# Finer interleaving of the sliding-window attention pairs with the expert rows, and a score bank for each head

**Trace summary.** One profiled execution on the slowest core, in us unless ns is written; L12 is line 12 of the kernel. 1 busy time (PEld: TensorE's weight loads), 2 busy tenths in 40 slices (PEclk: granted clock), 3 DMA queues, 4 the chain that ended last, 5 costly groups with the idle time before them and its releaser, 6 DMA issues.

```text
span 3210.9 us, 30888 instructions
## 1 busy us (share of the span) xinstructions
PE 2407.8 (75%) x9176; PEld 1076.9 (34%) x9176; DVE 2332.6 (73%) x5657; ACT 641.2 (20%) x2154; POOL 1947.3 (61%) x2079
## 2 busy tenths in 40 slices
PE   8956878888777767766767767877677677777777
PEld 6733434435222423233322332333232222222211
DVE  2358878778777778778777777767787777777774
ACT  2221322222202212121221221212121111011110
POOL 0017666666667565656567656556667666666675
PEclk9968999999999888889899979888889999999999
DMA  5369999999999899999999999999999999999999
GB/s 154 105 197 393 384 399 390 397 397 395 393 406 406 320 366 375 392 337 368 373 393 407 396 327 387 364 372 331 387 379 406 407 406 406 406 406 404 384 408 361
DMA packets 411091, 1178.68 MB, mean 367 GB/s; under 512 B 36656, under 2 KB 139056, under 8 KB 410928
## 3 DMA queue, kind: packets, MB, share of 16 engines
q0 software_dynamic: 294912, 1073.87, 86.2%
q1 hardware_dynamic: 116016, 102.85, 10.3%
HBM read 1172.38 MB, written 4.19 MB: 366 GB/s over the span
## 4 chain that ended last, share of the span: by engine, by line
PE 33%; DMA 26%; DVE 22%; issue 9%; POOL 8%; ACT 2%; DVEq 0%; ACTq 0%; SPq 0%; POOLq 0%
DMA u_ring<-in_peer_u,expert 20%; PE acc L905 12%; DVE u_ring L1224 8%; PE qk_bank L722 7%; DMA v_ring<-in_peer_v,row_expert 6%; POOL v_ring L448 4%; POOL u_ring L448 4%; PE vo_bank L729 2%; DVE x_cur L1220 1%; PE vo_bank L851 1%; PE t_bank L840 1%; PE vo_bank L879 1%; DVE h L1232 1%; DVE top L1141 1%; PE z_bank L773 1%
## 5 line engine op out<-in xcount | busy, mean ns | idle before, releaser
L905 PE MATMUL acc<-v_ring,weight 128*32 128x512 f32 x4096 | 1433.1, 668 | 395.9 <-DMA v_ring<-in_peer_v,row_expert 326.8
L1224 DVE CUSTOM_DVE_ANT_0 u_ring<-u_ring,x_cur 128x1024 f32<-128x1024 f32 x1024 | 1225.0, 1217 | 440.9 <-DMA u_ring<-in_peer_u,expert 426.4
L448 POOL DMA_INDIRECT v_ring<-in_peer_v,row_expert x1024 | 974.4, 952 | 721.9 <-PE acc L905 461.2
L448 POOL DMA_INDIRECT u_ring<-in_peer_u,expert x1024 | 969.7, 947 | 528.4 <-issue 268.1
L905 PEld LDWEIGHTS acc<-v_ring,weight 128*32 128x32 f32 x4096 | 325.6, 117 | 1320.5 <-DMA v_ring<-in_peer_v,row_expert 709.5
L722 PE MATMUL qk_bank<-peer_xT,w_pq 128*128 128x256 f32 x1024 | 229.5, 383 | 0.7 <-ACT peer_xT L490 0.7
L621 ACT ACTIVATE weight<-row_mask,row_coef 128x32 f32<-128x32 f32 x1024 | 223.9, 306 | 2.1
L722 PEld LDWEIGHTS qk_bank<-peer_xT,w_pq 128*128 128x128 f32 x1024 | 194.4, 192 | 26.8 <-ACT peer_xT L490 1.1
L604 ACT ACTIVATE gelu_exp<-g 128x16 f32<-128x16 f32 x64 | 13.6, 212 | 941.6 <-DVE g L1241 941.5
L1232 DVE TENSOR_TENSOR h<-acc,h 128x512 f32<-128x512 f32 x128 | 82.2, 683 | 70.7 <-PE acc L905 70.7
L887 PE MATMUL t_bank<-octet_is,coef_rep 128*128 128x16 f32 x128 | 25.7, 277 | 123.4 <-DVE coef_rep L1256 123.4
(11 more groups left out here) (187 smaller groups left out, 2524.0 us busy)
## 6 DMA issues: line engine op xcount, KB each, us to landing
w_pq<-in_peer_w_query SPq DMA_DIRECT2D x32, 1024.0 KB, 16.5
u_ring<-in_peer_u,expert POOLq DMA_INDIRECT x1024, 12.8
v_ring<-in_peer_v,row_expert POOLq DMA_INDIRECT x1024, 12.8
w_queries<-in_sb_w_qkv SPq DMA_DIRECT2D x16, 512.0 KB, 8.3
w_k<-in_sb_w_qkv SPq DMA_DIRECT2D x16, 512.0 KB, 9.5
w_v<-in_sb_w_qkv SPq DMA_DIRECT2D x16, 512.0 KB, 8.1
wo<-in_sb_w_o SPq DMA_DIRECT2D x16, 512.0 KB, 5.7
w_queries<-in_sw_w_qkv SPq DMA_DIRECT2D x4, 2048.0 KB, 38.3
```

What stands on the lines that cost most here:

```text
L448: pool.indirect_dma_start(ring[:, slot, :], None, table.rearrange("l e d -> (l e) d"), bass.IndirectOffsetOnAxis(ap=rows, axis=0), element ...
L905: ins = pe.matmul(acc[c][g * GROUP_ROWS:(g + 1) * GROUP_ROWS, :], weight[:, octet_of(k), :], v_ring[:, k % SLOTS, c * BANK:(c + 1) * BANK] ...
L1224: dve.tensor_tensor_reduce(row, row, x_cur[:], 1.0, 0.0, ALU.mult, ALU.add, hid[:, n % 2, k:k + 1]).then_inc(u_slots_free, 1)
```

**Starting point.**

| What | Before |
| --- | --- |
| Median time | 3208.03 us |
| Profiled execution, its span | 3212.76 us, 3210.9 us |
| TensorE (matmul), VectorE, ScalarE, GpSimd busy | 75%, 73%, 20%, 61% |
| Gathers (the software queue) | 1073.87 MB, 86.2% of 16 DMA engines |
| DMA mean over the span | 367 GB/s |
| GB/s from 240 to 880 us (eight of 40 slices, layer 0's pairs) | 393 384 399 390 397 397 395 393 |
| GB/s from 1040 to 1680 us (p = 2) | 320 366 375 392 337 368 373 393 |
| GB/s from 1760 to 2400 us (p = 3) | 396 327 387 364 372 331 387 379 |
| GB/s from 2480 us on (no pairs) | 407 406 406 406 406 404 384 408 361 |

**Computes.**

```python
def sliding_window_attention(x, w_qkv, q_gain, k_gain, sinks, w_o):   # layer 1
    q, k, v = split(x @ w_qkv)              # 16 query heads, 4 key/value heads of 64
    q, k = rmsnorm(q, q_gain), rmsnorm(k, k_gain)      # by head
    scores = einsum(q, band(k)) * HEAD_DIM ** -0.5 - slopes * dist   # a window of 128
    m = maximum(max(scores), sink); p = exp(scores - m)
    probs = p / (sum(p) + exp(sink - m))
    return einsum(probs, band(v)) @ w_o

def peer(x, w_query, sub_keys, expert_u, expert_v):    # after the attention of each layer
    q = (xt @ w_query).reshape(T, 8, 2, 128)
    sc = einsum(q, sub_keys)                # 8 heads, 2 x 128 keys
    ...                                     # top 16 of each half, then of their 256 sums
    expert = i1 * 128 + i2; gate = softmax(cand_s)
    h = einsum('cd,chkd->chk', xc, expert_u[expert])
    coef = gate * gelu(h)
    return einsum('chk,chkd->cd', coef, expert_v[expert])
```

**Patch.** On TensorE, `project1` is cut in its k, v and q parts. In layer 1's pair slots, the first of the parts (k, or q where the slot has no k and v) comes before the coefficients (`rows`), unless the slot before held a pair. `score_head` is cut in three, with v tiles between them, in all slots of the second and last branch below (those of layer 0's pairs keep it whole). The groups of v tiles become smaller: a slot with a pair, keys and values and a head had the groups 2, 4, 2, 2, 2, 2, 2 and has 2, 2, 2, 1, 2, 1, 1, 2, 1, 1, 1. ScalarE takes the square root (`root1`) between the two parts of its PEER copies, before the copy of the queries. The second head of a pair scores into `qk_bank`, not into the bank of the first.

```diff
         v_sets = [v_tok, u_ring[:, 0, 2 * NS:3 * NS].rearrange("p (t c) -> p t c", c=P)]
         o_banks = {0: x_cur[:, 0:NS], 1: o_part}
         z_banks = {0: [z_own[:], acc[0][:]], 1: [z_own[:]] * 2}
+        sw_banks = [z_own, qk_bank]
         t_banks = {0: [t_own[:], acc[1][:]], 1: [t_own[:]] * 2}
 
 
...
                     copy_o1(p, i, a)
 
 
-            def copy_scores(head):
+            def copy_keysT(head):
 
                 act.wait_ge(keysT_done, head + 1)
                 act.activation(keysT[:].rearrange("p a b -> p (a b)"), vo_bank[:, 0:2 * P],
                                ACT.Copy).then_inc(keysT_ready, 1)
+
+            def copy_pq(head):
+
                 act.wait_ge(pq_done, head * 2 + 2 + CREDIT)
                 act.activation(pqT[:].rearrange("p a s -> p (a s)"), qk_bank[:], ACT.Copy).then_inc(pqT_ready, 1)
                 act.wait_ge(score_done, head + 1)
                 act.wait_ge(tops_ready, head * NT)
                 act.activation(scores[:].rearrange("p t a n -> p (t a n)"), vo_bank[:], ACT.Copy).then_inc(scores_ready, 1)
+
+            def copy_scores(head):
+                copy_keysT(head)
+                copy_pq(head)
 
             def unit_gate(n):
 
...
                     gates0(p, i, 0)
                 elif i is not None:
                     copy_proj1(p, i)
-                if head is not None:
+                    if head is not None:
+                        copy_keysT(head)
+                    root1(p, i)
+                    if head is not None:
+                        copy_pq(head)
+                if head is not None and (i is None or p == 1):
                     copy_scores(head)
                 if i is not None and p == 1:
                     gates0(p, i, 1)
...
                     copy_o0(p, i, 0)
                     copy_attnT0(p, i, 2)
                 elif i is not None:
-                    root1(p, i)
                     copy_headT1(p, i)
                     exp1(p, i, 0)
                     exp1(p, i, 1)
...
                 ins.then_inc(o_done, 1)
 
 
-            def project1(p, i):
+            def project_k1(p, i):
+                pe.wait_ge(wkv_landed, 32 * (KV_PAIRS * (p % 2) + i // GROUP + 1))
+                project(qk_bank[:, NS:2 * NS], w_k, attn_xT).then_inc(kv_done, 1)
+
+            def project_v1(p, i):
+                project(vo_bank, w_v, attn_xT).then_inc(kv_done, 1)
+
+            def project_q1(p, i):
                 j = i // GROUP
-                if i % GROUP == 0:
-                    pe.wait_ge(wkv_landed, 32 * (KV_PAIRS * (p % 2) + j + 1))
-                    project(qk_bank[:, NS:2 * NS], w_k, attn_xT).then_inc(kv_done, 1)
-                    project(vo_bank, w_v, attn_xT).then_inc(kv_done, 1)
                 pe.wait_ge(wq_landed, 16 * (KV_PAIRS * (p % 2) + j + 1))
 
                 heads = w_queries[:].rearrange("p k (a g c) -> p k a g c", a=2, g=GROUP)
...
                 rows = slice(a * DH, (a + 1) * DH)
                 if a == 0:
                     pe.wait_ge(headT_ready, i + (PAIRS * (p % 2) + 1))
-                else:
-                    pe.wait_ge(swz_read, i * 2 + (2 * PAIRS * (p % 2) + 1))
                 for n in range(NT):
                     c = P if p % 2 == 0 and n == 0 else 0
-                    ins = pe.matmul(z_own[:, n * WIN + c:(n + 1) * WIN], qT[rows, n * P:(n + 1) * P],
+                    ins = pe.matmul(sw_banks[a][:, n * WIN + c:(n + 1) * WIN], qT[rows, n * P:(n + 1) * P],
                                     kT_win[rows, j, n * P + c:n * P + WIN], start=True, stop=True)
                 ins.then_inc(swz_done, 1)
 
...
                 peer_query(0)
                 peer_query(1)
                 peer_scores(head)
+
+            def start_score(head):
+                keys_T(head)
+                peer_query(0)
 
             def peer_query(half):
                 project_T(qk_bank[:, half * NS:(half + 1) * NS], w_pq[:, :, half * P:(half + 1) * P],
...
                     pe.wait_ge(xT_ready, 2 * NT * (2 * s + 3))
                 if p < STAGES and j == TURN_SLOT + 1:
                     pe.wait_ge(xT_ready, 2 * NT * (2 * p + 2))
+
+                if before is None:
+                    if i is None and head is not None:
+                        start_score(head)
+                    elif i is not None and p > 1 and i % GROUP == 0:
+                        project_k1(p, i)
+                    elif i is not None and p > 1:
+                        project_q1(p, i)
                 rows(n)
                 v_rows(0, 2)
                 if before is not None:
                     pe.wait_ge(h_added, NT * (PAIRS * p + before) + 2 + CREDIT)
                 if i is None:
-                    v_rows(2, 4)
                     if head is not None:
-                        score_head(head)
+                        if before is not None:
+                            start_score(head)
+                        v_rows(2, 4)
+                        peer_query(1)
+                        v_rows(4, 5)
+                        peer_scores(head)
+                        v_rows(5, 6)
                         pe.wait_ge(scores_ready, head + 1)
-                    v_rows(4, 6)
+                    else:
+                        v_rows(2, 6)
                     if p < STAGES and (s and j == NORM_SLOT or j == TURN_SLOT):
                         pe.wait_ge(row_expert_ready, n + 1)
                         pe.wait_ge(row_coef_ready, n)
...
                     output(p, i, 1, [qk_bank[:], vo_bank[:]])
                     v_rows(14, TOPK)
                 else:
-                    project1(p, i)
-                    v_rows(2, 6)
+                    if i % GROUP == 0:
+                        project_v1(p, i)
+                        v_rows(2, 4)
+                        project_q1(p, i)
+                    elif before is not None:
+                        project_q1(p, i)
+                        v_rows(2, 4)
+                    else:
+                        v_rows(2, 4)
+                    v_rows(4, 6)
                     if head is not None:
                         pe.wait_ge(q_copied, i + (PAIRS * (p % 2) + 1))
-                        score_head(head)
+                        start_score(head)
+                        v_rows(6, 7)
+                        peer_query(1)
+                        v_rows(7, 9)
+                        peer_scores(head)
+                    else:
+                        v_rows(6, 9)
                     pe.wait_ge(row_expert_ready, n + 1)
                     pe.wait_ge(row_coef_ready, n)
+                    v_rows(9, 10)
                     transpose_heads1(p, i)
-                    v_rows(6, 8)
+                    v_rows(10, 11)
                     z1(p, i, 0)
                     z1(p, i, 1)
-                    v_rows(8, 10)
+                    v_rows(11, 13)
                     transpose1(p, i, 0)
+                    v_rows(13, 14)
                     if head is not None:
                         pe.wait_ge(scores_ready, head + 1)
                     apply1(p, i, 0)
+                    v_rows(14, 15)
                     transpose1(p, i, 1)
-                    v_rows(10, 12)
+                    v_rows(15, TOPK)
                     apply1(p, i, 1)
-                    v_rows(12, 14)
                     output(p, i, 0, [z_own[:], t_own[:]])
                     output(p, i, 1, [qk_bank[:], vo_bank[:]])
-                    v_rows(14, TOPK)
 
             for n in range(ALL_UNITS):
                 slot(n)
...
                 j = i // GROUP
                 hd = i + (GROUP * j + GROUP * a)
                 slope, sink = neg_slope[:, hd:hd + 1], sink_b[:, hd:hd + 1]
-                z = z_own[:].rearrange("p (n w) -> p n w", n=NT)
+                z = sw_banks[a][:].rearrange("p (n w) -> p n w", n=NT)
                 base = 2 * PAIRS * (p % 2) + a + 1
                 dve.sem_clear(dve_step)
                 dve.wait_ge(swz_done, i * 2 + base)
```

**Estimate beforehand.** TensorE's order inside layer 1's pair slots was taken as the bound. Gains of 16 us (slots with keys), 20 (other pair slots with head), 6 (pairs without head) and 4 (ordinary slots) sum to 46: 3162 us, range 3118 to 3196.

**Effect.** The kernel now needs 1.6% less time.

The changed kernel takes 3160.02 us (median of 4 runs, 3153.59 to 3161.68) against 3209.27 us before in the same comparison: a ratio of 0.9835, 95% interval 0.9819 to 0.9851, about 49 us. The profiled span fell from 3210.9 to 3151.7 us, the share of TensorE's granted clock rose from 0.914 to 0.945.

The account below looks back on a forecast made before the run.

Parts of the forecast that it names:

- What bounds the pair slots: Layer 1's pair slots: TensorE's long blocks free v tiles late, stopping gathers; splitting them takes a full slot to 55 us.
- the forecast's floor of 47.6: Slot with pair, keys, values and head: its bytes at 409 GB/s would need 47.6 us, against 59.15 us taken.
- The wait for the square root is on the path: VectorE in eight slots: root ahead of the query copy removes 42.9 us of waiting, up to 9.2 us each.
- The price of small groups: TensorE, slot with keys: a group costs the same whatever its size; eleven for seven adds 7.7 us.
- The strongest counterforce: All 16 pair slots: smaller groups delay transposes and scores VectorE awaits, some 2 us each, giving 3240 us; slower 0.06.
- The step that failed: Ordinary slots, DMA nearly full: the scoring there gives about 4 us; eight pairs without a head about 6.
- 16 + 20 + 6 + 4: Gains in us: four full slots, four other head slots with a pair, eight pairs without a head, scoring in ordinary slots.
- the term of the pairs without a head: The eight pair slots without a head: about 6 us gained in all.
- that of the slots without a pair: Scoring in ordinary slots, where the DMA is nearly full: about 4 us gained in all.
- The terms of 20, 6 and 4: Head slots with a pair but no keys, some 5 us each; pairs without a head; scoring in ordinary slots.

**Why the prediction was right in its time and wrong in where the time came from.**

A stage has 16 slots, 0 to 15. Slots 2, 3, 5, 6, 8, 9, 11 and 12 hold a pair; of these 2 and 8 also keys, values and a head, 6 and 12 also a head. Slots 4 and 10 hold a head alone, each behind a pair slot without one. Slot times are those between VectorE's copies into `x_cur`, as means of both stages with layer 1's pairs; "in four" is their sum over both slots and both stages.

**The main cause.** One path of kernels gives the sum: before 3210 us (3209.3 to 3211.3 in the three comparisons); square root ahead of the query copy, 3181.8 (-28); projections in parts, own bank and cut scoring of slots without a pair beside it, 3180.9 (-1); a new end of the pair slot, which takes all 16 v tiles before the output projection instead of 14, five of them in one group right behind the scores of q and k, with all in front of these scores as before, 3141.2 (-40); then, with the small groups and the cut scoring in the front of the pair slots (eleven tiles ahead of these scores, not eight), the changed kernel, 3160.0 (+19). Two parts make the gain, the root's place and the end of the pair slots; the finer cut of the front gives back 19 us. Sizes depend on the order: putting back the root alone cost 14 us, putting back the end alone 12.5 us. The front and the end, each as before or new, make four kernels, all with the root's new place and the parted projections (us; slots as means):

| Front, end | Kernel | 2, 8 | 6, 12 | 3, 9 | 5, 11 | 4, 10 |
| --- | --- | --- | --- | --- | --- | --- |
| before, before | 3180.9 | 44.7 | 53.4 | 51.0 | 42.7 | 49.9 |
| new, before | 3172.5 | 49.6 | 52.5 | 51.6 | 42.8 | 45.1 |
| before, new | 3141.2 | 44.7 | 49.6 | 49.5 | 42.7 | 44.5 |
| new, new (the change) | 3160.0 | 49.5 | 49.1 | 49.9 | 43.3 | 43.4 |

The new front always costs slots 2 and 8 some 5 us each. What it gives in slots 4 and 10 the new end gives as well: beside the end as before the front gains 8 us in all, beside the new end it loses 19.

**What bounds the pair slots: in the slots with keys TensorE's long blocks were the smaller reason.** The forecast was that v tiles come free too late in these slots while TensorE runs projections and a whole head in long blocks, and that splitting the blocks helps. That gathers waited is so: GpSimd stood 71.0 us before v tiles that were not free in the four slots with keys and values. But with the square root moved alone, and the blocks whole, this fell to 41.2 us, and the slots from 53.1 to 46.7 us. The parts of the projections (with the own bank) brought 2 us a slot more. With the head's scoring still in one block and the v groups behind it as before, these slots moved 397 to 404 GB/s and took 44.7 us, less than the forecast's floor of 47.6, which came from the longer stretch of 59.15 us between TensorE's slot starts. Cutting that block and the groups finer made them 49.5 us. Moving v tiles earlier paid in the other slots, as the table shows. The last stage, which has no pairs, took 647 us either way.

**The wait for the square root is on the path: right, but its slots were not looked at.** The forecast took its 42.9 us over eight slots as one sum, and gave the four head slots with a pair but no keys more (5 us each) than the four with keys (4 us each). VectorE's wait was 8.9 to 9.2 us in each slot with keys and values, and 0.6 to 2.3 us in each of the others. With the root moved alone the former kind (slots 2 and 8) fell from 53.1 to 46.7 us, the latter (6 and 12) stayed at 53.4 to 53.5. Beside the rest of the change the root's place was worth only 14 us, since in the slots with keys the wait for the scores of q and k grew in its stead, from 8.4 to 36.0 us in four. A longest wait of 9.2 us beside a mean of 42.9 / 8 = 5.4 us had said that it was uneven.

**The price of small groups: right in kind.** The forecast took 1.92 us for every further group, whatever its size, 7.7 us in a slot with keys. TensorE's time on v tiles in the two stages rose from 689 to 779 us; in the slots with keys and values, where seven groups became eleven, from 14.1 to 20.4 us, 6.3 us each. TensorE's whole busy time in one of them rose from 39.35 to 43.25 us, 3.9 us, where the forecast had 7.7 less 4 for a higher clock (granted 0.84 before, 0.94 after). But the slot's time follows the next point, not this sum: with the front as before and the new end, TensorE's time on v tiles there was 16.5 us, with both as before 11.9, and the slots took 44.7 us either way. This is how the price shows in slot 2 of p = 2 after the change, on TensorE's timeline (one tile, two, one, each for itself):

```profile
1065.95 1.90 PE L922 MATMUL acc<-v_ring,weight 128*32 128x512 f32 x4
1067.78 3.72 PE L734 MATMUL qk_bank<-peer_xT,w_pq 128*128 128x256 f32 x16
1071.43 1.92 PE L922 MATMUL acc<-v_ring,weight 128*32 128x512 f32 x8
1073.28 1.16 PE L896 MATMUL vo_bank<-keysT,pqT 128*128 128x128 f32 x8
1074.37 1.90 PE L922 MATMUL acc<-v_ring,weight 128*32 128x512 f32 x4
1076.21 0.66 PE L831 MATMUL t_bank<-ident,work 128*128 128x128 f32 x4
```

The Trainium skill, page "TensorE: Matmul & The Clock Gate", section "Part 3: Packing small matmuls — row/col tiling", has matmuls that fill only a part of the array run together in one span when they go to different column groups; by that rule a group of one to four tiles costs the same, and this trace agrees, 1.90 us for one and 1.92 for two.

**The strongest counterforce was named, and it was at work.** The way to a slower kernel was that the small groups put off the scores of q and k that VectorE waits for, some 2 us a slot in all 16 pair slots. In slot 2 of p = 2 VectorE now waits 9.1 us for them, as long as it had waited for the root; with the front put back it is 4.06 us:

```profile
1079.58 0.35 DVE L1179 SCALAR_TENSOR_TENSOR work<-dist,neg_slope,z_bank 128x128 f32<-128x128 f32 x1 [9.15 <-PE qk_bank L841]
```

```profile
1080.69 0.35 DVE L1172 SCALAR_TENSOR_TENSOR work<-dist,neg_slope,z_bank 128x128 f32<-128x128 f32 x1 [4.06 <-PE qk_bank L841]
```

For both heads of the pair, in four slots, these waits are 36.0 us in the changed kernel and 16.3 with its front put back; the slots took 49.5 and 44.7 us. So slots 2 and 8 gained 3.6 us each (forecast: 4): 6.4 from the root, 2.0 beside it from the rest in front of the scoring, less 4.8 by the finer front. The effect was half-seen: it sits in four slots with some 5 us each, not in 16 with 2.

**The step that failed: slots behind a pair slot.** The forecast gave about 4 us to all slots without a pair together, for the cut of their own scoring, and 6 us to the pairs without a head. The latter gained nothing (slots 3 and 9 -0.6 us each, 5 and 11 +0.6), but slots 4 and 10, which hold a head's scoring and no pair and stand behind a pair slot, gained 6.5 us each (49.9 to 43.4 us), 26 us in four, half of what the two stages lost. That cut alone, in the kernel before, left the time at 3212.3 us. The forecast had read each slot by itself. Before the change TensorE's list had two v tiles behind the output projection, at the start of the next slot; here is that stretch between slots 3 and 4 of p = 2 before the change:

```profile
1149.13 3.03 PE L905 MATMUL acc<-v_ring,weight 128*32 128x512 f32 x8
...
1154.73 1.13 PE L741 MATMUL z_bank<-wo,oT 128*128 128x512 f32 x2
1155.69 1.02 PE L741 MATMUL t_bank<-wo,oT 128*128 128x512 f32 x2
1156.55 1.02 PE L741 MATMUL qk_bank<-wo,oT 128*128 128x512 f32 x2
1157.41 1.02 PE L741 MATMUL vo_bank<-wo,oT 128*128 128x512 f32 x2
1158.36 1.92 PE L905 MATMUL acc<-v_ring,weight 128*32 128x512 f32 x8
```

and GpSimd and VectorE around it. The gather had waited 5.07 us for a tile to come free; it was released by the group that began at 1149.13 us, thus still at the slot's end and ahead of the output. The addition waits 2.32 us for the two tiles behind the output:

```profile
1152.42 0.94 POOL L448 DMA_INDIRECT v_ring<-in_peer_v,row_expert  x1 [5.07 <-PE acc L905]
```

```profile
1160.36 1.29 DVE L1232 TENSOR_TENSOR h<-acc,h 128x512 f32<-128x512 f32 x2 [2.32 <-PE acc L905]
```

In slot 4 of p = 2 VectorE then waited 9.8 us for u tiles before the change, 3.2 us after it. That the order of v tiles in the pair slot ahead carries this, not the cut of the scoring in slots 4 and 10, is shown: with that scoring cut alone these slots stayed at 49.5 us; with the pair slots' order behind the scoring as before and all else changed they took 49.9; with the end changed but the front as before 44.5, with the front changed but the end as before 45.1. So either part does most of it, and together they bring little more (43.4).

**Why the time came out all the same.** The forecast's 46 us were 16 + 20 + 6 + 4; the changes by slot in the profiled executions are 14 + 17 + 0 + 26, less some 3 us in the other slots without a pair. The first two sums are near, though the second has another cause (with the root alone slots 6 and 12 stayed at 53.4 us, with the new end they fell to 49.6); the term of the pairs without a head was 6 us too large and that of the slots without a pair 19 too small. The terms of 20, 6 and 4 had been put down without a row to work them out from. As kernels the 50 us from 3210 to 3160 are 28 + 1 + 40 - 19, and no term of the forecast stands for the 40, whose largest part lies in slots 4 and 10 (5.4 us each). That 3162 us came so near the measured 3160 is luck in good part.

**What stays open.** The end of the pair slot is worth 40 us with the front as before and 12.5 with the new one. In the profiled executions 14 of the 20 us between the two cases lie in slots 4 and 10, which the new front had shortened already: VectorE's wait for u tiles in them was 36.2 us with both as before and 17.9 with the new front alone. Where the rest lies is not taken apart. In the step of 40 us the parts of the end are not told from each other: no tile behind the output, single tiles between the steps, and the one group of five, which the changed kernel does not have.

**What to carry to other kernels.**

When slots hand over a ring's tiles to each other, read a slot's end together with the start of the next: here the order of the v tiles in a pair slot on TensorE was paid for in the next slot, by VectorE. Test the parts of such a change in pairs, not only alone: two that cure the same wait do not add up (8 and 40 us alone, 21 together). A wait's total over several places is no mean to be spread evenly; look at each place before pricing it. And, by the same runs, cutting work finer to keep a ring moving pays only where the cut does not stand ahead of something another engine already waits for: here 7 groups became 11 and the same slot exchanged a 9.0 us wait for one of 9.1.

**What the runs showed of the hardware.**

In the two pair stages the granted clock of TensorE was 0.89 before, 0.94 after the change, 0.93 with the front as before, while the time of these stages went from 1535 to 1481 and 1466 us: the shortest of the three did not have the highest clock. In slot 2 of p = 2 before, TensorE stood still for 4.15 us, and the four transposes behind that took 1.09 us; with the root moved alone it did not stop there and the same four took 0.60 us, the granted clock was 0.71, a mean of both levels (1.2 and 2.4 GHz), over the 6.4 us around the former and 1.00 (2.4 GHz) over the 3.5 us around the latter:

```profile
1082.38 1.09 PE L816 MATMUL t_bank<-ident,work 128*128 128x128 f32 x4 [4.15 <-DVE work L1120]
```

```profile
1071.49 0.60 PE L827 MATMUL t_bank<-ident,work 128*128 128x128 f32 x4
```

The same page of the Trainium skill, "TensorE: Matmul & The Clock Gate", section "What's actually happening", says that "the default state is throttled, and activity releases the throttle"; by that rule the time after an idle stretch is the slow one, and these rows agree.
